# Layer 1's prompt attention: masks on TensorE, suffix sums in two fp32r terms, value products in pairs, memory heads interleaved, and the stored memory read back during FFN 0

## What was changed

The diff is cut: plain renamings, unchanged bodies and the semaphores' list are left out.

**Masks.** A constant `later` holds -2^100 where the key is not earlier than the query. Four more fp32r products per head add it to the diagonal blocks of the scores in PSUM; softplus of such a score is 0, and so is the exponential. GpSimd's selects are gone.

**Sums.** ScalarE rounds softplus to fp32r (`high`), GpSimd subtracts (`sb_lows`), and TensorE sums both terms in fp32r. The two parts, softplus and four constants lie in the space of the page rings, which are free by then.

**Value products.** They are issued for two heads at once, alternating, after the sums of the second. Weights of even heads are written to `sb_even`, of odd ones in place. `sbz` has four buffers, and scores run three heads ahead.

**Memory heads.** `mem_scores(0)` is issued within the stick-breaking loop. Scores of a + 2 wait only for the exponential of head a; value products go to bank 5.

**Memory's read-back.** It is issued at position `S_POS + 57` in two halves, into slots that the FFN's last chunk (six blocks instead of eight) leaves free. VectorE scales it at the first down-projection piece of that chunk and splits the first half at the second; the second half is split after the FFN. The split of the normed prompt goes, two eighths each, into the first four steps of `mix_in(1)`.

Buffers:

```diff
-        sbt = [scr[:, 2560 * p:2560 * p + SBW] for p in range(2)]
-        sbz = [scr[:, 2560 * p + SBW:2560 * p + 2 * SBW] for p in range(2)]
+        sbz = [scr[:, SBW * p:SBW * p + SBW] for p in range(4)]
+        sbt = [ringF[:, SBW * p:SBW * p + SBW] for p in range(2)]
+        sb_hi, sb_lo = ([ringR[:, SBW * (a + p):SBW * (a + p) + SBW] for p in range(2)] for a in (2, 4))
+        identR, onesR, triR, laterR = (ringR[:, 6 * SBW + P * k:6 * SBW + P * k + P] for k in range(4))
+        sb_even = hhf[:, 4 * TOK:4 * TOK + SBW]
```

TensorE:

```diff
+                        mm(PSf[:, SBO[kc]:SBO[kc] + w], zT[r:r + 64, 4 + j, P * kc:P * kc + P],
+                           zT[r:r + 64, j, P * kc:SEQ], start=True, stop=False)
+                        last = mm(PSf[:, SBO[kc]:SBO[kc] + P], identR, laterR, start=False, stop=True)
...
+                def suffix_sums(h):
+                    pe.wait_ge(splo_ok, h + 1)
+                    if h:
+                        pe.wait_ge(zr_ok, h)
+                    parts_ = (sb_hi[h % 2], sb_lo[h % 2])
+                    for kc in range(TT):
+                        w = SEQ - P * kc
+                        o = 2048 + SBO[kc]
+                        for x in parts_:
+                            last = mm(PSf[:, o:o + w], triR, x[:, SBO[kc]:SBO[kc] + w], start=(x is parts_[0]), ...
+                        for k2 in range(kc + 1, TT):
+                            w2 = SEQ - P * k2
+                            for x in parts_:
+                                last = mm(PSf[:, o + P * (k2 - kc):o + P * (k2 - kc) + w2], onesR, ...
...
+                def values(p):
+                    pe.wait_ge(w_ok, 2 * p + 2)
+                    if p:
+                        pe.wait_ge(hl_ok, HL_BASE[4] + p)
+                    for kc in range(TT):
+                        w = SEQ - P * kc
+                        for h in (2 * p, 2 * p + 1):
+                            r = 64 * (h % 2)
+                            last = mm(PS[r:r + 64, 3, P * kc:SEQ], vT[:, kc, SBD * h:SBD * h + SBD],
+                                      sbw(h)[:, SBO[kc]:SBO[kc] + w], start=(kc == 0), stop=(kc == TT - 1))
...
+                for h in range(SBH):
+                    suffix_sums(h)
+                    if h + 3 < SBH:
+                        scores(h + 3)
+                    if h == SBH - 2:
+                        mem_scores(0)
+                    if h % 2:
+                        values(h // 2)
...
+                mem_scores(1)
+                pe.wait_ge(zr_ok, SBH)
+                for a in range(4):
+                    pe.wait_ge(pn_ok, 4 + a + 1)
...
+                    if a + 2 < 4:
+                        mem_scores(a + 2)
+                    pe.wait_ge(B4.free, B4.n)
+                    pe.wait_ge(B6.free, B6.n)
+                    if a:
+                        pe.wait_ge(po_out, 4 + a)
```

SyncE:

```diff
-                if pos == S_POS + 75:
-                    sp.wait_ge(piece_done, 100)
+                if pos == S_POS + 57:
+                    sp.wait_ge(piece_done, 80)
                     sp.wait_ge(memd_st, 16)
-                    sp.dma_start(flat2(memR), memD).then_inc(memd_in, 16)
+                    for a in range(2):
+                        sp.dma_start(flat2(memR1[a]), memD[:, 1024 * a:1024 * a + 1024]).then_inc(memd_in, 16)
```

GpSimd (in the place of sb_masks):

```diff
+            def sb_lows():
...
+                for h in range(SBH):
+                    pool.wait_ge(sphi_ok, h + 1)
+                    gp.tensor_tensor(sb_lo[h % 2], sbt[h % 2], sb_hi[h % 2], ALU.subtract).then_inc(splo_ok, 1)
```

ScalarE:

```diff
+                softplus(0)
+                key_rows(0)
+                high(0)
+                key_rows(2)
+                softplus(1)
                 for h in range(SBH):
+                    if h + 1 < SBH:
+                        high(h + 1)
+                    if h and h % 2 == 0:
+                        outputs(h // 2 - 1)
+                    if h + 2 < SBH:
+                        softplus(h + 2)
                     act.wait_ge(zr_ok, h + 1)
+                    if h >= 2 and h % 2 == 0:
+                        act.wait_ge(sbo_done, h // 2)
+                    fn(sbw(h), sbz[h % 4], ACT.Exp).then_inc(w_ok, 1)
+                mem_exp(0)
+                outputs(3)
```

VectorE:

```diff
+                evict(0)
+                key_rows(1)
+                evict(1)
+                softplus(0)
+                key_rows(3)
+                evict(2)
+                softplus(1)
                 for h in range(SBH):
+                    dve.wait_ge(r_done, h + 1)
+                    tt(sbz[h % 4], sbz[h % 4], PSf[:, 2048:2048 + SBW], ALU.subtract).then_inc(zr_ok, 1)
+                    if h + 3 < SBH:
+                        evict(h + 3)
                     if h and h % 2 == 0:
                         token_low(h // 2 - 1)
+                    if h + 2 < SBH:
+                        softplus(h + 2)
+                mem_max(0)
                 token_low(3)
```

VectorE, FFN 0, chunk 2, down-projection (ScalarE: memory_high(0) at k == 1):

```diff
+                        if c == 2 and l == 0 and k == 0:
+                            dve.wait_ge(memd_in, 32)
+                            for q in range(KD):
+                                last = ts(memH[:, q, :], memR1[q // 4][:, q % 4, :], c_mem(1, q), None, ALU.mult)
+                            last.then_inc(memh_ok, 1)
                         add_piece(l, "ffn", base + i, i, k, cols)
+                        if c == 2 and l == 0 and k == 1:
+                            memory_low(0)
```

VectorE, mix_in(1) (ScalarE: hi_split(2, PROMPT, (2 * i, 2 * i + 1)) behind the next weight split):

```diff
+                    if l and i < 4:
+                        norm_split(2, 3, lambda k: c_mix(1, k), PROMPT, (2 * i, 2 * i + 1))
```

More of the change, by code:

```diff
@@ L981, in sb_prompt @@
                 for h in range(SBH):
[L982 to L1006, removed]
@@ L1750, in ffn, with sb_constants @@
                         i += 1
-            def softplus_prompt(h):
-                act.wait_ge(z_read, h + 1)
-                if h >= 2:
-                    act.wait_ge(sbo_done, h - 1)
-                abs_exp_ln(sbt[h % 2], sbz[h % 2], zl_ok)
-            def sb_prompt():
-                for t in (0, 2):
+            def sb_constants():
+                act.wait_ge(k_used, 64)
+                act.wait_ge(v_used, 64)
+                for dst, src in ((identR, ident), (laterR, later), (triR, tri), (onesR, ones)):
+                    last = copy(dst, src[:, :])
+                last.then_inc(sbc_ok, 1)
@@ new lines, in mem_exp, with softplus, high, key_rows @@
+            def mem_exp(h):
+                act.wait_ge(sbo_done, 3)
+                act.wait_ge(mx_ok, 4 + h + 1)
+                tables(LNEXP)
+                for t in range(TT):
+                    last = fn(pb[h % 2][:, t, :], PS[:, 2 * (h % 2) + t // 2, 256 * (t % 2):256 * (t % 2) + 256], ACT.Exp,
+                              scale=MSC, bias=s_mx(h % 2)[:, t:t + 1], accum_out=s_sum(h % 2)[:, t:t + 1])
+                last.then_inc(pe_ok, 1)
+            def sb_prompt():
+                def softplus(h):
+                    act.wait_ge(z_read, h + 1)
+                    if h >= 2:
+                        act.wait_ge(splo_ok, h - 1)
+                    abs_exp_ln(sbt[h % 2], sbz[h % 4], zl_ok)
+                def high(h):
+                    act.wait_ge(spr_ok, h + 1)
+                    if h >= 2:
+                        act.wait_ge(r_done, h - 1)
+                    copy(sb_hi[h % 2], sbt[h % 2]).then_inc(sphi_ok, 1)
+                def key_rows(t):
@@ new lines, in sb_prompt, with mem_prompt_sb @@
+                mem_exp(0)
+                outputs(3)
+            def mem_prompt_sb():
+                mem_exp(1)
+                heads = PS[:, 7, 0:64].rearrange("p (j b c) -> p j b c", j=4, c=2)
+                act.wait_ge(bf_done, NB)
+                for c in range(2):
+                    copy(hh[64 * c:64 * c + 64, 0:4, SEQ:TOK], heads[64 * c:64 * c + 64, :, :, c])
+                copy(hh[:, 4:8, SEQ:TOK], mixS[:, 4:8, 0:NB]).then_inc(xhi_ok, 1)
+                for a in range(4):
+                    B4.get(act, ("pT", 1, a, 0))
+                    copy(pT[a % 2][:, 0, :], PS[:, 4, :]).then_inc(B4.free, 1)
+                    act.wait_ge(po_done, 4 + a + 1)
+                    copy(hh[:, 4 + a, 0:SEQ], PS[:, 5, :]).then_inc(pohi_ok, 1)
+                    if a + 2 < 4:
+                        mem_exp(a + 2)
@@ L1833, in _, with norm_split @@
                 norm = 0
-            def norm_split(stage, s, gains, cols):
+            def norm_split(stage, s, gains, cols, ks=range(KD)):
                 w = cols[1]
-                pl.norm += 1
+                if 0 in ks:
+                    pl.norm += 1
                 dve.wait_ge(rstd_ok, pl.norm)
@@ L1843, in whole @@
                     stt(htmp[k % 4][:, 0:w], xT[:, k, 0:w], gains(k), r, ALU.mult, ALU.mult).then_inc(htmp_ok, 1)
-                for k in range(4):
-                    whole(k)
-                for k in range(KD):
+                if 0 in ks:
+                    for k in range(4):
+                        whole(k)
+                for k in ks:
```

(21 more changed lines are left out.)

208 lines of the change are left out of this document (122 added, 86 removed).

## What the kernel has to compute

```python
z = einsum('bqhd,bkhd->bhqk', q, kb) * scale + bias_f
mask = arange(end)[None, :] < qpos[:, None]              # earlier keys only
log_fail = where(mask, log_sigmoid(-z), 0.0)             # -softplus(z)
after = cumsum(log_fail, axis=3, reverse=True) - log_fail
w = where(mask, exp(log_sigmoid(z) + after), 0.0)
out = einsum('bhqk,bkhd->bqhd', w, vb)
...
s = einsum('blhd,bmhd->bhlm', mqn, mk) * (MEM_HEAD_DIM ** -0.5)
p = softmax(s, axis=-1)
m_out = einsum('bhlm,bmhd->blhd', p, mv)
```

## The kernel as it stood

| | |
|---|---|
| median of three runs | 1879.29 us |
| profiled execution | 1881.05 us |
| its span, first to last instruction | 1879.3 us |
| mean granted clock of TensorE | 0.908 |
| busy: PE, DVE, ACT, POOL | 87%, 40%, 33%, 30% of the span |
| FFN 0 ends, layer 1's memory products begin | 1053 us, 1069 us |
| stick-breaking stage | 1240.5 to 1365.5 us |
| memory attention of layer 1 | to 1417 us |
| out-projection and FFN 1, stores | to 1879 us |

### One profiled run, no edit

One profiled execution on the slowest core, in us unless ns is written; L12 is line 12 of the kernel. 1 busy time (PEld: TensorE's weight loads), 2 busy tenths in 40 slices (PEclk: granted clock), 3 DMA queues, 4 the chain that ended last, 5 costly groups with the idle time before them and its releaser, 6 DMA issues.

```text
span 1879.3 us, 25299 instructions
## 1 busy us (share of the span) xinstructions
PE 1630.4 (87%) x9377; PEld 1252.1 (67%) x9377; DVE 749.2 (40%) x1038; ACT 620.5 (33%) x1056; POOL 557.0 (30%) x522
## 2 busy tenths in 40 slices
PE   6689998875978999989998469988669899999997
PEld 4467665543656666666765346654338899999997
DVE  2650003144486676666767561023331322122121
ACT  3312224222244333343333322244222443243342
POOL 1221222000223333333333143321103344444443
PEclk9887999666988999999999789978869999999999
DMA  7564997633446889879979666610012232332322
GB/s 239 179 224 133 304 308 252 216 114 109 145 150 179 258 284 334 281 255 313 305 224 313 237 229 219 206 41 0 1 45 68 61 97 92 90 90 90 91 79 84
DMA packets 288482, 325.96 MB, mean 173 GB/s; under 512 B 13690, under 2 KB 205808, under 8 KB 288036
## 3 DMA queue, kind: packets, MB, share of 16 engines
q1 hardware_dynamic: 286168, 316.56, 52.6%
q0 software_dynamic: 2192, 7.78, 1.1%
HBM read 315.48 MB, written 8.99 MB: 173 GB/s over the span
## 4 chain that ended last, share of the span: by engine, by line
PE 63%; DVE 13%; DMA 6%; SPq 5%; ACT 5%; issue 5%; POOL 2%; DVEq 0%; ACTq 0%; POOLq 0%
PE PS L455 41%; PE PS L469 4%; SPq L1133 3%; DMA wring<-w_ffn_up 3%; PE PS L494 3%; PE PS L414 2%; PE PS L404 2%; DVE prod L2116 2%; SPq L1129 2%; PE PS L907 1%; PE PS L764 1%; DVE scr L2121 1%; DVE hl_r L1849 1%; DVE scr L1843 1%; PE PS L1005 1%
## 5 line engine op out<-in xcount | busy, mean ns | idle before, releaser
L1260 POOL TENSOR_TENSOR parts<-wring,parts 128x512 fp32r<-128x512 f32 (+1 forms) x400 | 517.9, 1297 | 1170.1 <-ACT parts L1349 1169.1
L455 PE MATMUL PS<-hh_r,parts 128*128 128x260 f32 (+1 forms) x2880 | 722.3, 340 | 41.8 <-POOL parts L1260 22.0
L455 PEld LDWEIGHTS PS<-hh_r,parts 128*128 128x128 f32 x2880 | 497.8, 192 | 133.6 <-issue 76.4
L1349 ACT ACTIVATE parts<-wring 128x512 fp32r<-128x512 f32 (+1 forms) x400 | 247.9, 624 | 863.8 <-PE PS L455 676.0
L455 PE MATMUL PS<-hl_r,parts 128*128 128x260 f32 (+1 forms) x1440 | 464.8, 335 | 0.0
L455 PEld LDWEIGHTS PS<-hl_r,parts 128*128 128x128 f32 x1440 | 277.5, 193 | 28.1 <-issue 1.8
L455 PE MATMUL PS<-E_r,parts 128*128 128x260 f32 (+1 forms) x1584 | 262.3, 325 | 5.3 <-POOL parts L1260 2.9
L455 PEld LDWEIGHTS PS<-E_r,parts 128*128 128x128 f32 x1584 | 227.6, 190 | 44.2 <-issue 21.0
L2116 DVE TENSOR_TENSOR prod<-kring,PS 128x1024 f32<-128x1024 f32 x128 | 150.1, 1214 | 19.9 <-DMA kring<-cache_sb_k 19.8
L2121 DVE TENSOR_REDUCE scr<-prod 128x16 f32<-128x1024 f32 x128 | 149.8, 1213 | 0.0
L2296 DVE TENSOR_TENSOR xT<-xT,PS 128x512 f32<-128x512 f32 (+1 forms) x64 | 44.2, 691 | 204.3 <-PE PS L455 204.2
(11 more groups left out here) (278 smaller groups left out, 1519.8 us busy)
## 6 DMA issues: line engine op xcount, KB each, us to landing
vring<-cache_sb_v SPq DMA_DIRECT2D x256, 256.0 KB, 4.1
kring<-cache_sb_k SPq DMA_DIRECT2D x256, 256.0 KB, 3.7
wring<-w_ffn_up SPq DMA_DIRECT2D x88, 512.0 KB, 5.5
wring<-w_ffn_down SPq DMA_DIRECT2D x16, 1024.0 KB, 6.8
kring<-w_ffn_up SPq DMA_DIRECT2D x12, 1024.0 KB, 9.9
vring<-w_ffn_up SPq DMA_DIRECT2D x10, 1024.0 KB, 10.2
wring<-w_mem_kv SPq DMA_DIRECT2D x8, 1024.0 KB, 7.9
wring<-w_in_gla SPq DMA_DIRECT2D x8, 1024.0 KB, 11.5
```

What stands on the lines that cost most here:

```text
L455: last = mm(PS[:, bank + c, 0:w], parts[:, q, a, P * k:P * k + P], x[:, k0 + kk, o:o + w], start=(q == 0 and k == 0 and a == 0 and x is sr ...
L1260: gp.tensor_tensor(part_as(n, 1, src, w), src, part_as(n, 0, src, w), ALU.subtract).then_inc(wlo_ok, 1)
L1349: return fn(dst, src, ACT.Copy)
```

## Expected

A chain through every engine, no full engine, was the bound before the out-projection. Gains of 51.4 us up to it and 16.5 from the memory reload: 1881.05 - 68 = 1813, less 1.8 for the median, 1811 us; range 1788 to 1842.

## Measured

The kernel now needs 2.4% less time.

The changed kernel takes **1838.26 us** (median of four runs, 1834.27 to 1839.18) against 1882.13 (four runs, 1878.12 to 1886.9): ratio 0.976, interval 0.9736 to 0.9784. The forecast was 1811 us in a range of 1788 to 1842. The measured time lies in the range, but it is the time of rival 1, and the gain is 44 us where 68 were worked out. The profiled execution took 1834.27 us (span 1832.5), 46.8 less than the one of before. One run of a later experiment (grouped masks) took 2568.98 us at a clock of 0.553, a slow state, and is left out of its figures.

A forecast was written before the change was run, and what follows sets the result against it.

The forecast's parts named there:

- rival 1: Stick-breaking: TensorE at clock 0.6, 128-column products 0.24 us, turn 26.6 us, no better than before; 1838 us, chance 0.17.
- The GpSimd low part: Stick-breaking sums: GpSimd subtraction of 1280 columns takes 3.0 us, beside ScalarE's next softplus, 1 to 2 us early at TensorE.
- sums in two terms: Stick-breaking: 2 x 2560 fp32r columns on TensorE take 2.9 us a head (2.4 to 3.9).
- a pair of value products: Stick-breaking: two heads' value products overlap on separate partitions, 2.5 us for both; 4.8 if one after the other.
- the reload: Between layers: earlier stored-memory load moves page products 20.3 us forward, FFN 0 pays some back; sum -16.5 us, between -21 and -10.
- the memory attention: After stick-breaking: TensorE is the bound, 32 us at half clock, about 20 at full; 26 taken until the out-projection.
- The loop of queues: Stick-breaking: a two-head turn through TensorE, VectorE and ScalarE queues takes 20.3 us instead of 26.5.
- the price of the mask products: Stick-breaking scores: four 128-column fp32r products per head at 0.12 us each, scores with them 2.9 us (2.7 to 3.4).
- The rule it held: Stick-breaking: TensorE stops of 4 to 7 us a turn are followed by slow products; at clock 0.83, 8.3 us becomes 10.0.
- The start: Start of stick-breaking: first scores at 1243.3, then head 0's chain through the engines to sums(0) at 1263.
- the rule the prediction cited: Two-input VectorE and GpSimd SBUF instructions exclude each other; a softplus pass waits up to 3.0 us, a profile row gives 0.7.
- Small edits: Two more GpSimd DMAs per layer and one more constant stand in waits; if neither is covered, 1 to 2 us.

The follow-up runs named there:

- grouped masks: Changed kernel with masks in bf16 and the four of a head in a row behind its four score products: 1823.16 us (0.9699 of the kernel before).
- the reload undone: Changed kernel with stored memory read back after FFN 0's last products, as before, run twice: 1845.42 us (0.9812 of the kernel before) and 1845.52 (0.9796).

## Review

### Why the prediction came out at 1811 and not at 1838

**Right by its steps.** Both parts gain, and none of the gain comes from anywhere else. The selects are gone, and with them that chain. The wait for stored memory is gone, the scaling hides in FFN 0. The GpSimd low part took 2.90 to 2.97 us (forecast 3.0); sums in two terms at full clock 2.9 (2.9); a pair of value products runs side by side, in 2.3 us at full clock and 4.5 at half (in the first profile of the reload undone; forecast 2.5 at full); the memory attention from the pair's last low part to the out-projection takes 24.5 us (26). The loop of queues at 20.3 us a turn was right too, as the kernels without or with grouped masks show (19.3 to 20.3), though its sum leaves out the 0.3 us of hand-overs that it had just counted.

**The step that failed: the price of the mask products.** The forecast put 0.12 us on each, 0.24 at most, by columns and type. Measured in place they cost (3.88 - 2.35) / 4 = 0.38 us at full and, with 4.6 us for the scores alone, (7.06 - 4.6) / 4 = 0.6 at half clock. At the clock of 0.65 that made TensorE, and not the loop of queues, the bound: in the turn of 23.4 us it has no stop (the next, of 21.3 us, has one of 5.9). The forecast's turn counted only the 8.3 us of TensorE that lie on the chain. TensorE's whole work of a turn is by its own terms 2.5 + 2 x 2.9 + 2 x 2.9 = 14.1 us at full clock, and 16.0 were measured at 0.97 with the dear masks; at a low clock that, and not the chain, fills the turn. The forecast didn't lay the two side by side. With grouped masks the stage is 13.4 us shorter, and the forecast missed it by 14.3 from scores(0) to the out-projection's first product (136.6 for 122.3). The prediction looked for the price of a product in rows of its width and type, not in what stood on either side of it.

**Luck.** That rival 1's 1838 us is the measured time is a sum of misses: it had a turn of 26.6 us (23.4 and 21.3), masks at 0.24 us (0.38 at full clock), a memory attention of 31 us (24.5) and the whole of the reload, 16.5.

**The clock by the wrong sign.** The forecast expected a clock of 0.83, as of stops of 4 to 7 us a turn. From 1257 to 1302 us there were no stops, and it was 0.59 to 0.65. The rule it held, that stops make slow products, fits the value products behind a 5.9 us wait and not the rest. What lowers the clock in a stretch without a stop is not shown: with cheap masks and this order the turns have 0.75 to 0.88 whether the scores use 64 rows or 128, and the changed kernel's instructions had 0.97 in one turn of one profile. Rival 1 had the clock of 0.6 and dear masks, but from stops and from the fp32 rate.

**The start.** Sums(0) came 25.6 us after scores(0) (19.7): scores 7.1 instead of 5.6, and VectorE's last softplus pass, ready at 1244.1, ran at 1248.86 behind an eviction that waited for scores(1). The forecast had summed the chain of head 0 and left out what stood ahead of it on VectorE. That is not all of it: with the order put right, and masks grouped, sums(0) still come 18.8 us after scores(0), with TensorE busy nearly all the time at half clock.

**The reload.** The stage between the layers gave 16 to 18 us (20.3). Part of the difference is a delay of VectorE beside GpSimd: the four passes at 1059.99 took 4.79 us instead of 2.74 beside two GpSimd passes of 3.23 together, and so in all nine profiles with the reload (4.79 to 4.81) and in none of the three without (2.74). That fits the rule the prediction cited (the Trainium skill, SBUF — State Buffer, Who interferes with whom), and is 2.05 us here, between its 3.0 and the row's 0.7. FFN 0 paid 4.8 us in this pair of profiles (3.8) and 6 in the mean. Net 11 to 12 in profiles, 7 in the runs, of 16.5; why the two differ is open, beyond the 6 us by which the first profile of the reload undone was fast elsewhere.

**Small edits.** The cover named for GpSimd's extra issues was its waits for ScalarE's parts. For the last panel there is no cover: two issues more are 1.0 us, inside the 1 to 2 of the bound. Another 1.5 us of this pair's 2.8 are the last 72 products, slow in seven of nine profiles with the same issues.

Still open: how much of the scatter of FFN 0's end belongs to the reload, and what lowers the clock where TensorE doesn't stop.

### What to carry to other kernels

Price a small product by its neighbours: between products on another number of rows it waits for the end of the one ahead and holds up the next (0.38 us a mask here), and four of them in a row behind one change cost 0.21 us together. A TensorE that is busy without a stop is no sign of full clock: read the granted clock of the stretch. Beside the chain, add up each engine's whole work in a turn at the clock it may get. Take a second profile before you explain a difference of a few microseconds. When an operation moves from an engine with slack to the one that will be the bound, look next at the order of that engine's queue: here the order of values and sums was worth 11 us of the stage, behind the masks' 13.

### What the hardware showed that I had not expected

- A 128-row mask between 64-row products: 0.38 us of TensorE at full clock; the same product among 128-row ones 0.065; four bf16 ones in a row behind the 64-row ones 0.21 together.
- Granted clock 0.70 over a stage in which TensorE is busy 88%, 0.59 to 0.65 over 45 us of it without a stop; 0.87 at 74% with 128-row scores. The changed kernel's stick-breaking instructions had 0.70 in four profiles and 0.78 in a fifth.
- Moving seven small stores off GpSimd's queue gained 2.8 us of 457.1 at the end: 3.5 us of issues stood ahead of the last low part.
